# PSUM banks and shared buffers handed out by rank in a planned transformer-layer kernel

**Profile.** One profiled execution on the slowest core, in us unless ns is written; L12 is line 12 of the kernel. 1 busy time (PEld: TensorE's weight loads), 2 busy tenths in 40 slices (PEclk: granted clock), 3 DMA queues, 4 the chain that ended last, 5 costly groups with the idle time before them and its releaser, 6 DMA issues.

```text
span 1897.7 us, 27709 instructions; the slowest of 8 cores (1875.4 to 1897.7 us)
## 1 busy us (share of the span) xinstructions
PE 1805.3 (95%) x8362; PEld 786.8 (41%) x8362; DVE 987.9 (52%) x1603; ACT 766.3 (40%) x1355; POOL 189.8 (10%) x362
## 2 busy tenths in 40 slices
PE   5999999996999999999999999999996999998997
PEld 2444454442444444444443444443432323443442
DVE  3576513164343232546767545565675577544445
ACT  4613232245411101453647324464563476343343
POOL 1111111010000000001010001110110000210200
PEclk9999999998999999999999999999998999999998
DMA  9389967623553232345321454575533204794922
GB/s 229 63 163 192 168 144 124 154 43 96 124 120 51 46 59 45 52 85 129 64 42 34 95 128 77 104 132 100 90 51 120 73 1 71 139 205 73 159 46 93
DMA packets 99016, 189.08 MB, mean 100 GB/s; under 512 B 26160, under 2 KB 50096, under 8 KB 97712
## 3 DMA queue, kind: packets, MB, share of 16 engines
q0 software_dynamic: 51552, 112.94, 37.4%
q1 hardware_dynamic: 47312, 74.26, 12.3%
HBM read 280.95 MB, written 19.14 MB: 158 GB/s over the span
## 4 chain that ended last, share of the span: by engine, by line
PE 83%; DVE 5%; DMA 5%; issue 3%; ACT 3%; SPq 0%; DVEq 0%; ACTq 0%; POOLq 0%
PE ps L920 39%; PE ps L929 19%; PE ps L1028 4%; PE ps L978 4%; PE ps L1016 3%; PE ps L1020 3%; PE ps L1055 2%; PE ps L1069 2%; PE ps L1047 2%; DMA arena<-pos 2%; DMA arena<-x 2%; DVE arena L1233 2%; PE ps L911 2%; ACT arena L1107 1%; DVE arena L1255 1%
## 5 line engine op out<-in xcount | busy, mean ns | idle before, releaser
L920 PE MATMUL ps<-arena 128*128 128x512 bf16 x3872 | 871.0, 380 | 7.5 <-DVE arena L1233 5.0
L920 PEld LDWEIGHTS ps<-arena 128*128 128x128 bf16 x3872 | 379.1, 98 | 467.8 <-issue 22.9
L929 PE MATMUL ps<-arena 128*128 128x512 bf16 x1936 | 440.8, 380 | 3.5 <-DMA arena<-wda 1.5
L1255 DVE SCALAR_TENSOR_TENSOR arena<-ps,arena 128x512 f32<-128x512 f32 x352 | 236.7, 688 | 172.7 <-PE ps L929 171.5
L1247 DVE TENSOR_TENSOR arena<-ps,arena 128x512 bf16<-128x512 f32 x242 | 166.4, 689 | 262.0 <-PE ps L920 233.9
L929 PEld LDWEIGHTS ps<-arena 128*128 128x128 bf16 x1936 | 188.9, 98 | 231.8 <-issue 11.6
L1187 ACT ACTIVATE arena<-ps 128x512 bf16<-128x512 f32 (+3 forms) x336 | 175.1, 573 | 141.4 <-PE ps L1020 134.9
L1129 ACT ACTIVATE arena<-ps 128x512 bf16<-128x512 f32 x117 | 69.9, 598 | 296.1 <-PE ps L920 294.1
L1375 DVE TENSOR_TENSOR arena<-arena 128x512 f32<-128x512 f32 (+3 forms) x312 | 187.2, 653 | 1.6 <-ACT arena L1187 1.4
L1237 DVE TENSOR_TENSOR arena<-ps,arena 128x512 f32<-128x512 f32 x125 | 85.9, 689 | 195.8 <-ACT arena L1126 195.5
L1107 ACT ACTIVATE arena<-arena 128x512 bf16<-128x512 f32 (+1 forms) x208 | 117.8, 613 | 168.2 <-PE ps L911 105.3
(11 more groups left out here) (101 smaller groups left out, 915.8 us busy)
## 6 DMA issues: line engine op xcount, KB each, us to landing
arena<-wgu POOLq DMA_DIRECT2D x126, 512.0 KB, 5.3
arena<-wdb POOLq DMA_DIRECT2D x88, 192.0 KB, 3.8
arena<-wda POOLq DMA_DIRECT2D x96, 160.0 KB, 3.6
arena<-win_s SPq DMA_DIRECT2D x46, 256.0 KB, 4.7
arena<-x SPq DMA_DIRECT2D x16, 512.0 KB, 8.0
arena<-x SPq DMA_DIRECT2D x8, 1024.0 KB, 17.6
arena<-wo_s SPq DMA_DIRECT2D x24, 256.0 KB, 2.7
arena<-xk_s SPq DMA_DIRECT2D x24, 256.0 KB, 3.9
```

Of the source, the lines that this page charges most:

```text
L920: ins = e.matmul(ps[:, b, :], lhsT=wt[:, 0 if kind == "gate" else 1, kc, :], rhs=xn[:, kc, :], start=kc == 0, stop=kc == 7)
L929: ins = e.matmul(ps[:, b, :], lhsT=wt[:, (f - f0) * 128:(f - f0 + 1) * 128], rhs=self.AT[self.unit_at[si, f, t]], start=f == f0, stop=f == ...
L1255: e.scalar_tensor_tensor(out=h, in0=ps[:, b, :], scalar=0.5, in1=h, op0=ALU.mult, op1=ALU.add).then_inc(S["dadd"], 1)
```

**Timings so far.**

- time, median of 3 runs: 1901.0 us (lowest 1899.69)
- time of the profiled execution: 1899.37 us
- its span, slowest core (core 7, late): 1897.7 us
- spans of the late cores 1, 3, 5, 7: 1892.2, 1893.2, 1894.3, 1897.7 us
- spans of the early cores 0, 2, 4, 6: 1875.4, 1880.7, 1877.9, 1877.6 us
- core 7: TensorE busy: 1805.3 us (95%)
- core 7: VectorE, ScalarE, GpSimd busy: 987.9, 766.3, 189.8 us
- granted TensorE clock, mean of each core: 0.979 to 0.982

**Task.**

```python
h = h + 0.5 * swiglu(rmsnorm(h), gate1, up1, down1)        # (silu(x@gate) * (x@up)) @ down
z = rmsnorm(h) @ w_in
c_q, c_kv, k_rope, z_pool = jnp.split(z, [256, 384, 448], axis=-1)
a = mla_group(c_q, c_kv, k_rope, ...)                      # 4 heads, causal softmax attention
p = pool_group(z_pool, pool_w, pool_scale)                 # windows 2, 4, 8, 16
h = h + jnp.concatenate([a, p], axis=-1) @ w_out
h = h + memory_cross_attention(rmsnorm(h), rmsnorm(mem), w_mq, w_mkv, w_mo)
h = h + 0.5 * swiglu(rmsnorm(h), gate2, up2, down2)
return rmsnorm(h, final_norm)
```

**Patch.**

`Slots.get` takes a rank. It is served only when the idle slots suffice for its own request and for all waiting requests of a lower rank number, or of the same rank and asked earlier. A pair is now one request for two. The banks are asked for with rank 0 (tails of attention, softmax sums of cross-attention, norms of a source that lies in PSUM), 1 (pairs of attention), 2 (other norms), 5 (all else, the default), 8 (down) and 9 (gate and up). The same queue serves all other shared buffers, with the default rank. The four output transfers of a tile share one semaphore, which is waited for once.

```diff
 class Slots:
     def __init__(self, plan, items, since=()):
-        self.plan, self.idle = plan, [(i, tuple(since)) for i in items]
-
-    def get(self):
-        while not self.idle:
+        self.plan, self.idle, self.asked, self.n = plan, [(i, tuple(since)) for i in items], [], 0
+
+    def get(self, rank=5, many=1):
+        self.n += 1
+        me = (rank, self.n, many)
+        self.asked.append(me)
+        while len(self.idle) < sum(a[2] for a in self.asked if a <= me):
             yield None
+        self.asked.remove(me)
         fin = self.plan.fin
-        i = min(range(len(self.idle)), key=lambda k: max([fin.get(n, 1e9) for n in self.idle[k][1]], default=0.0))
-        return self.idle.pop(i)
-
-    def pair(self):
-        while len(self.idle) < 2:
-            yield None
-        one = yield from self.get()
-        two = yield from self.get()
-        return one, two
+        self.idle.sort(key=lambda s: max([fin.get(n, 1e9) for n in s[1]], default=0.0))
+        got = [self.idle.pop(0) for _ in range(many)]
+        return got[0] if many == 1 else got
+
+    def pair(self, rank=5):
+        return (yield from self.get(rank, 2))
...
     def norm(...):
-        b, bf = yield from self.banks.get()
+        b, bf = yield from self.banks.get(0 if src_banks else 2)
...
     def s_units(self):
-                        bg, gf = yield from self.banks.get()
+                        bg, gf = yield from self.banks.get(9)
...
-                        bu, uf = yield from self.banks.get()
+                        bu, uf = yield from self.banks.get(9)
...
     def s_downs(self):
-                    b, bf = yield from self.banks.get()
+                    b, bf = yield from self.banks.get(8)
...
     def s_attn(self, t):
-                bs = yield from self.banks.pair()
+                bs = yield from self.banks.pair(1)
...
-                    bs = yield from self.banks.pair()
+                    bs = yield from self.banks.pair(1)
...
     def s_tail(self, t, p, nk, pvb):
-            b, bf = yield from self.banks.get()
+            b, bf = yield from self.banks.get(0)
...
     def s_xexp(self, t, k, b):
-        b, bf = yield from self.banks.get()
+        b, bf = yield from self.banks.get(0)
...
     def s_final(self, i):
-            yield Job("sp", "out", (i, q), 0, [("app", "fin", t, 2 * q + 1)], sem="out%d_%d" % (i, q), inc=16, size=524288)
-            self.finals.append(("out", i, q))
+            yield Job("sp", "out", (i, q), 0, [("app", "fin", t, 2 * q + 1)], sem="out%d" % i, inc=16, size=524288)
+        self.finals.append(("out", i, 3))
```

More of the change, by code:

```diff
@@ L65 @@
 class Plan:
-    LAT = {"pe": 0.30, "act": 0.12, "dve": 0.12}
+    LAT = {"pe": 0.30, "act": 0.12, "dve": 0.12, "pool": 0.15}
     def __init__(self):
```

**Estimate beforehand.** The prediction took TensorE on the late cores (busy 1805 of 1898 us on the slowest) as the bound, so only its holes could be filled: 14 us and 6 us, 1901 - 20 = 1881 us, range 1850 to 1905.

**Effect.** Change in run time: -1.2%.

The changed kernel takes 1880.1 us (median of 4 runs) against 1901.6 us; the ratio is 0.988 with a 95% interval of 0.9839 to 0.9922. It is faster by 1.2%.

A forecast was written before the change was run, and what follows sets the result against it.

The forecast's parts named there:

- The second hole: Late cores, 1400 to 1500 us: leftover FFN2 of tile 5 fills half of a hole costing about 28 us, 14 us.
- The first hole: Late cores, 400 to 500 us: earlier x transfers win a quarter of a hole costing about 24 us, 6 us.
- The sum: Whole kernel, read off the slowest late core: 14 us and 6 us give 20 us, 1901 - 20 = 1881 us.
- The other side: All three attention stretches: waiting pair requests reserve banks gate and up could use, TensorE waits on exponentials; about 1925 us.

**Why the prediction was right, and where it was not.**

The prediction was 1881 us, by filling holes of TensorE on the late cores, and the kernel took 1880.1 us. The main cause is the one it named. On the late cores (those with tiles 5 to 7) attention of tile 6 gets PSUM banks ahead of gate, up and down products, so it ends about 25 us earlier on core 7 (the output projection behind it ran from 1421.7 us before, and from 1394 to 1396 us after), and FFN2 work of tile 5 is left to run beside tile 6's output projection, norm and cross-attention, where TensorE had stood idle for 18.1 of the 100 us from 1400 us on, at a mean granted clock of 0.88. After the change 22.9 us of tile 5's products run there, and 3.1 us are idle. With tile 6's attention alone asked for last, the late cores went back from 1874.9 to 1893.7 us. In the kernel before, with nothing but the last quarter of FFN2 of tile 5 held back until the output projection of tile 6 (the hold), they fell from 1897.2 to 1876.1 us. So work of tile 5 kept back is the cause, and rank is one way to keep it.

**What the kept work does.** The prediction had it fill the hole, and it does. A second effect wasn't foreseen. Before, tile 5 was done by then, and its final norm and its four output transfers stood ahead of tile 6's cross-attention norm and of the transfer of the stored blocks that its scores read; TensorE waited 9.3 us for that transfer, and 25.4 us lay between the last output product and the first score product. With the change it is 14.3 us, as the end of tile 5 comes some 70 us later. The hold does both things as well, so no run shows how the gain divides between them. What speaks for the filling is that with the hold the scores began 23.3 us after the last output product on core 3, nearly as late as before, and TensorE was all the same busy for 98.5 of the 100 us from 1400 us on.

**The second hole.** This is the stretch from 1400 to 1500 us on core 7, the slowest of before. The prediction valued it at 28 us (18.1 us idle and 10 us for the lower clock) and counted on half, 14 us. Its idle time fell from 18.1 to 3.1 us and its clock rose from 0.88 to 1.00; the whole span gave 16.9 us of idle time and 8.7 us of busy time at equal matmuls. The term of the sum was too small: nearly all of the hole was recovered, not half. The 8.7 us are of the whole span; the clock's part in this hole alone wasn't measured. The Trainium skill, TensorE: Matmul & The Clock Gate, Part 1, says that the throttled clock is the default state and that activity releases the throttle, with 1.2 and 2.4 GHz as the two levels; the rows agree, as the granted clock before was 1.00 from 1400 to 1425 us and 0.82 to 0.86 from there to 1500 us, where TensorE stood idle at times, and it was 1.00 once the stretch was full.

**The first hole.** This is the stretch from 400 to 500 us. The prediction counted 6 us here, on the step that the products of the memory tokens would come ahead of gate and up and so release the transfers of x sooner. That step failed: the ranks don't move these products. TensorE's order of work on the late cores, as the kernel's build lays it down, is the same in both kernels for the first 732 of its 1654 jobs, up to some 900 us, so nothing of this hole was changed. The rows show no more: TensorE was busy for 83.1 us before and 84.4 us after, at a clock of 0.91 both times. The transfer of x that core 7 waits for started 3.4 us sooner, at 432.7 us in place of 436.0 us. But on the four late cores it started between 432.5 and 437.2 us before and between 432.7 and 438.3 us after, so this is the spread of equal work and no gain of the change.

**The sum.** 14 + 6 = 20 us was forecast and about 21 us came. The first term was too small and the second was worth nothing, so it is in part luck that the sum came out. The gap between the slowest cores of the two profiles is 1897.7 - 1879.3 = 18.4 us, and core 7 alone gained 25.6 us, 3.4 of them by luck before anything differed; the sum was read off one core and holds for the slowest only roughly.

**The end was taken to belong to the late cores alone.** This is what the prediction left out. The early cores, at 1875 to 1881 us in the profile of before, stood nowhere in its sum, yet with the late cores mended the early ones would have held the kernel: with the hold alone in the kernel before, late cores were at 1876.1 us, early cores at 1885.2 us, and the kernel at 1890.2 us. The forecast of 1881 us silently needed the early cores to get faster as well. They did, by some 90 us, for a reason that the prediction didn't see. A queue without any rank already brings them from 1882.2 to 1776.8 us, and alone it gives the kernel nothing (ratio 1.0011).

**The other side.** Pairs of attention were feared to reserve banks and let TensorE wait for exponentials. The 1925 us for this case were worked out from no row. On core 7 the wait of score products for exponentials is 2.3 us in 3 waits, against 0.2 us in one before, so such a cost may be there, and it is at most a tenth of the gain. The output semaphore was counted as nothing. No experiment undid it by itself, but the queue without ranks has it and gained nothing, and the kernel before with the hold lacks it and brought the late cores as far down as the change.

**What to carry to other kernels.**

When one engine is full over most of the span, ask of each hole which independent work could have stood there and where that work was spent instead; a greedy order, here, used its filler at once, and it had to be kept for the stretch where the chain leaves the engine. Ask also what the finishing of that work sets off (a norm, a store) and whether it gets in the chain's way. One condition that holds a block of work back finds out what this is worth, before a scheme of ranks is built. And when one kind of core sets the end, write down how far the next kind is behind it: 15 us here, less than the gain.

**What the runs showed that was not expected.**

The early cores before had run for long stretches on one or two PSUM banks. This is the chain of core 0 of before (start, duration, what), with the scaled adds out of PSUM (L1255) and the down products (L929):

```profile
1200.28 1.47 PE ps L929 x6
1201.91 0.70 DVE arena L1255
1202.61 0.24 issue
1202.85 1.47 PE ps L929 x6
1204.48 0.70 DVE arena L1255
```

Each group of six matmuls waits until VectorE has emptied the bank of the one before: 2.57 us a turn for 1.47 us of products. In the 100 us from 1200 us on, core 0 was busy for 63.0 us at a clock of 0.85 and ran not one attention score product:

```profile
1200.00:1300.00 100.00, 63.01 (x222) 21.29 (x223) 32.68 (x49) 21.71 (x37) 10.57 (x20) 0.85 0.47 95
```

After, the same stretch has

```profile
1200.00:1300.00 100.00, 99.23 (x469) 40.47 (x467) 64.09 (x119) 56.53 (x106) 4.24 (x8) 1.00 0.28 54
```

By the order that the kernel's build lays down, six of the eight banks were parked there in tile 3's attention and tile 4's queries, four of them with finished or half-finished attention products, and every next step there needed one more bank or a pair. The free bank went to gate, up or down each time it came free, as a stream only sees a bank that is idle at its turn. That this was the state of the banks is read from the order and the bank numbers in it, and not measured: the trace doesn't name banks. The Trainium skill, Perfetto Trace Analysis, Identifying Performance Opportunities, says of consistent bubbles that there may not be enough SBUF or PSUM for the next tile; the rows above agree, with the same gap repeated, though here the banks were there and were held by work that couldn't go on.

Cores with the same program end well apart, and the slowest one counts. In the profiled execution of the kernel before with the hold, core 7 took 1892.4 us where core 3 took 1875.9 us. Core 7 fell behind in the first 200 us, where the order of work is the one of before. These are the second 100 us, core 3 first:

```profile
100.00:200.00 100.00, 95.62 (x487) 46.88 (x486) 65.33 (x119) 24.05 (x45) 17.79 (x33) 1.00 0.92 181
...
100.00:200.00 100.00, 87.93 (x421) 41.45 (x419) 57.90 (x107) 23.52 (x42) 14.27 (x27) 0.95 0.81 152
```

Over the 200 us TensorE of core 7 was busy for 10.1 us less than that of core 3 and ran 88 matmuls fewer, and its DMA engines moved less. Why is open. With such a spread, the queue without ranks plus the hold gained 19 us on the median late core and 16 us in the kernel's time, against the kernel before measured beside it.
